# RWKV tile front: the decay product as Exp of a running sum, key norms inverted per token and head, half of the token shift on ScalarE, and sigmoids computed as Tanh

## The edit

- Shift: ScalarE writes (1 - mu) * current in 14 blocks of 128 columns (placed after level 1), and VectorE adds mu * previous in 14 `scalar_tensor_tensor` instructions; before, VectorE made three passes of 1792 columns.
- Sigmoids are computed as Tanh of half the argument. The biases go in through the activation, four blocks of 128 columns each, read straight from PSUM. One VectorE instruction makes the gate's input from its Tanh.
- Decay: a running sum on VectorE, then two Exp on ScalarE give the decay product and its inverse; before, Exp, two passes, a scan of products and a reciprocal of 512 columns.
- Key norms: the squares are made on ScalarE; four small matmuls sum them to one row for each head and token, so that root, maximum and reciprocal work on 128 columns, and four matmuls spread the result back over the channels.
- The bonus factor goes into a small constant. GpSimd builds two constant matrices at the start.

```diff
-        vecs = sb("rwkv_vectors", [P, 6, 4])
-        mu = sb("mu", [P, NB])
+        vecs = sb("rwkv_vectors", [P, 9, 4])
+        mu, mu1 = sb("mu", [P, NB]), sb("one_minus_mu", [P, NB])
+        bonus = sb("bonus_ones", [P, 4, 2])
+        to_heads = sb("channels_to_heads", [P, 4, P])
+        from_heads = sb("heads_to_channels", [P, 4, P])
...
-                if sample:
-                    for n in range(NB):
-                        ins = nc.vector.tensor_tensor(shv[:, n], prev[:, n], cur[:, n], ALU.subtract)
-                else:
-                    ins = nc.vector.tensor_tensor(shv, prev, cur, ALU.subtract)
-                link(ins)
-                link(nc.vector.tensor_tensor(sh[:], sh[:], bc(mu[:], P), ALU.mult))
-                if sample:
-                    for n in range(NB):
-                        ins = nc.vector.tensor_tensor(shv[:, n], shv[:, n], cur[:, n], ALU.add)
-                else:
-                    ins = nc.vector.tensor_tensor(shv, shv, cur, ALU.add)
+                dve.wait_ge(half_mixed, t + 1)
+                for n in range(NB):
+                    ins = nc.vector.scalar_tensor_tensor(shv[:, n], prev[:, n], mu[:, n:n + 1], shv[:, n], ALU.mult,
+                                                         ALU.add)
                 link(ins)
                 dve.nop().then_inc(mixed, 1)
                 dve.nop().then_inc(x_used, 1)
 
-            def lora_sums(t):
-
-                link = chain(fch, 1 + FCH * t + 3)
-                dve.wait_ge(lora_out, t + 1)
-                nc.vector.tensor_tensor(g4(dec[:]), g4(ps[:, 3, :]), bc(vecs[:, 0, :], P), ALU.add)
-                link(nc.vector.tensor_tensor(g4(rate[:]), g4(ps[:, 7, :]), bc(vecs[:, 1, :], P), ALU.add))
-                dve.nop().then_inc(lora_used, 1)
-                link(nc.vector.tensor_tensor(g4(kk[:]), sh[:, 4:8, :], bc(vecs[:, 2, :], P), ALU.mult))
-                link(nc.vector.tensor_tensor(t1[:], kk[:], kk[:], ALU.mult))
-                dve.nop().then_inc(kk_sq, 1)
-
-            def keys(t):
+            def gate_input(t, u):
+
+                link = chain(fch, 1 + FCH * t + 1)
+                dve.wait_ge(lora_in, t + 1)
+                link(nc.vector.tensor_scalar(low[:, u, 1, :], low[:, u, 1, :], 0.5, 0.5, ALU.mult, ALU.add))
+
+            def decay_sums(t, sample):
+
+                link = chain(fch, 1 + FCH * t + 2)
+                dve.wait_ge(sig, t + 1)
+                link(nc.vector.tensor_scalar(dec[:], dec[:], 1.0, None, ALU.add))
+                link(nc.vector.tensor_tensor_scan(sums[:], notfirst[sample][:], dec[:], 0.0, ALU.mult, ALU.add))
+                dve.nop().then_inc(summed, 1)
+
+            def invert_norms(t):
+
+                link = chain(fch, 1 + FCH * t + 4)
+                dve.wait_ge(nrm_root, t + 1)
+                link(nc.vector.tensor_scalar(rn[:], rn[:], 1e-12, None, ALU.max))
+                link(nc.vector.reciprocal(rn[:], rn[:]))
+                dve.nop().then_inc(rn_ready, 1)
+
+            def channel_values(t, u, sample):
                 link = chain(fch, 1 + FCH * t + 6)
-                k = sh[:, 4:8, :]
-
-                dve.wait_ge(nrm_root, t + 1)
-                link(nc.vector.tensor_scalar(t2[:], t2[:], 1e-12, None, ALU.max))
-                link(nc.vector.reciprocal(t2[:], t2[:]))
-                link(nc.vector.tensor_tensor(kk[:], kk[:], t2[:], ALU.mult))
-
-                dve.wait_ge(sig, t + 1)
-                link(nc.vector.tensor_tensor(g4(t1[:]), g4(rate[:]), bc(vecs[:, 3, :], P), ALU.mult))
-                link(nc.vector.tensor_tensor(g4(t1[:]), g4(t1[:]), bc(vecs[:, 5, :], P), ALU.add))
-                link(nc.vector.tensor_tensor(k, k, g4(t1[:]), ALU.mult))
-
-            def channel_values(t, u, sample):
-                link = chain(fch, 1 + FCH * t + 12)
                 r, k = sh[:, 0:4, :], sh[:, 4:8, :]
                 size = DS if sample else CHUNK
 
+                dve.wait_ge(nb_ready, t + 1)
+                for q in range(4):
+                    cols = slice(P * q, P * q + P)
+                    ins = nc.vector.scalar_tensor_tensor(kk[:, cols], sh[:, 4 + q, :], vecs[:, 2, q:q + 1],
+                                                         ps[:, 7, cols], ALU.mult, ALU.mult)
+                link(ins)
+                dve.wait_ge(rates_ready, t + 1)
+                nc.vector.tensor_tensor(k, k, g4(t2[:]), ALU.mult)
+                krv = kr[:, u, :, 0, :]
                 dve.wait_ge(decays, t + 1)
-                link(nc.vector.tensor_tensor(t1[:], dec[:], notfirst[sample][:], ALU.mult))
-                link(nc.vector.tensor_tensor(dec[:], dec[:], t1[:], ALU.subtract))
-                link(nc.vector.tensor_tensor_scan(W[:, u, :], t1[:], dec[:], 0.0, ALU.mult, ALU.add))
-                link(nc.vector.reciprocal(t2[:], W[:, u, :]))
-
-                krv = kr[:, u, :, 0, :]
                 nc.vector.tensor_tensor(kr[:, u, :, 1, :], r, g4(W[:, u, :]), ALU.mult)
                 link(nc.vector.tensor_tensor(krv[:, :, 1:P], g4(kk[:])[:, :, 1:P], g4(W[:, u, :])[:, :, 0:P - 1],
                                              ALU.mult))
                 for n in range(4):
                     ins = nc.vector.tensor_copy(krv[:, n, :].rearrange("p (b i) -> p b i", i=size)[:, :, 0],
                                                 g4(kk[:])[:, n, :].rearrange("p (b i) -> p b i", i=size)[:, :, 0])
-                link(ins)
-                link(nc.vector.tensor_tensor(kk[:], kk[:], rate[:], ALU.mult))
-                nc.vector.tensor_tensor(beta[:, u], g4(kk[:]), g4(t2[:]), ALU.mult)
-                nc.vector.tensor_tensor(kap[:, u], k, g4(t2[:]), ALU.mult)
+                link(nc.vector.scalar_tensor_tensor(t1[:], rate[:], 1.0, kk[:], ALU.add, ALU.mult))
+                nc.vector.scalar_tensor_tensor(beta[:, u], g4(t1[:]), 0.5, g4(growth[:]), ALU.mult, ALU.mult)
+                nc.vector.tensor_tensor(kap[:, u], k, g4(growth[:]), ALU.mult)
                 link(nc.vector.tensor_tensor(g4(rk[:, u, :]), r, k, ALU.mult))
-                link(nc.vector.tensor_tensor(g4(rk[:, u, :]), g4(rk[:, u, :]), bc(vecs[:, 4, :], P), ALU.mult))
                 dve.nop().then_inc(ch_ready, 1)
...
-                    lora_sums(t + 1)
+                    gate_input(t + 1, 1 - u)
                     level(t, 4)
-                    keys(t + 1)
+                    decay_sums(t + 1, after_is_sample(t))
                     level(t, 5)
+                    invert_norms(t + 1)
                     channel_values(t + 1, 1 - u, after_is_sample(t))
...
+            nc.vector.tensor_scalar(mu1[:], mu[:], -1.0, 1.0, ALU.mult, ALU.add)
+            nc.vector.tensor_tensor(bonus[:], bc(vecs[:, 4, :], 2), hone[:].rearrange(
+                "p (o n) -> p o n", o=1).broadcast_to([P, 4, 2]), ALU.mult).then_inc(fch, 1)
...
+            def half_mix(t, sample):
+
+                act.wait_ge(x_got, 16 * t + 16)
+                act.wait_ge(tr, 1 + 4 * t)
+                for n in range(NB):
+                    if sample:
+                        cur = x[:, n, :].rearrange("p (b i) -> p b i", i=DS + 1)[:, :, 1:DS + 1]
+                        to = sh[:, n, :].rearrange("p (b i) -> p b i", i=DS)
+                    else:
+                        cur, to = x[:, n, 1:P + 1], sh[:, n, :]
+                    ins = nc.scalar.activation(to, cur, ACT.Identity, scale=mu1[:, n:n + 1])
+                ins.then_inc(half_mixed, 1)
...
-                nc.scalar.activation(low[:, u, 1, :], sh[:, 13, :], ACT.Sigmoid).then_inc(lora_in, 1)
+                nc.scalar.activation(low[:, u, 1, :], sh[:, 13, :], ACT.Tanh, scale=0.5).then_inc(lora_in, 1)
+
+            def key_squares(t):
+
+                for q in range(4):
+                    ins = nc.scalar.activation(t1[:, P * q:P * q + P], sh[:, 4 + q, :], ACT.Square,
+                                               scale=vecs[:, 2, q:q + 1])
+                ins.then_inc(kk_sq, 1)
 
             def rates(t):
 
-                act.wait_ge(lora_used, t + 1)
-                nc.scalar.activation(rate[:], rate[:], ACT.Sigmoid)
-                nc.scalar.activation(dec[:], dec[:], ACT.Sigmoid).then_inc(sig, 1)
+                act.wait_ge(lora_out, t + 1)
+                for d, bank, z in ((dec, 3, 6), (rate, 7, 7)):
+                    for q in range(4):
+                        ins = nc.scalar.activation(d[:, P * q:P * q + P], ps[:, bank, P * q:P * q + P], ACT.Tanh,
+                                                   scale=0.5, bias=vecs[:, z, q:q + 1])
+                ins.then_inc(sig, 1)
                 act.wait_ge(sig, t + 1)
-                nc.scalar.activation(dec[:], dec[:], ACT.Exp, scale=-DECAY).then_inc(decays, 1)
+                for q in range(4):
+                    ins = nc.scalar.activation(t2[:, P * q:P * q + P], rate[:, P * q:P * q + P], ACT.Identity,
+                                               scale=vecs[:, 8, q:q + 1], bias=vecs[:, 5, q:q + 1])
+                ins.then_inc(rates_ready, 1)
```

(76 more changed lines are left out.)

## The program it belongs to

```python
def rwkv_branch(p_a, shift_prev, state0, lp):
    p_prev = jnp.concatenate([shift_prev, p_a[:, :-1]], axis=1)
    ps = p_a + (p_prev - p_a) * lp['rwkv_mu']
    r, k, v = ps[..., :512], ps[..., 512:1024], ps[..., 1024:1536]
    ...
    w_log = -jax.nn.softplus(-(lp['rwkv_w0'] + jnp.tanh(w_lo) @ lp['rwkv_w2'])) - 0.5
    decay = jnp.exp(-jnp.exp(w_log))          # exp(-0.6065 * sigmoid(w0 + ...))
    a = jax.nn.sigmoid(lp['rwkv_a0'] + a_lo @ lp['rwkv_a2'])
    g = jax.nn.sigmoid(g_lo) @ lp['rwkv_g2']
    kk = (k * lp['rwkv_k_k']).reshape(B, S, 8, 64)
    kk = kk / jnp.maximum(jnp.sqrt(jnp.sum(jnp.square(kk), -1, keepdims=True)), 1e-12)
    k = k * (1.0 + (a - 1.0) * lp['rwkv_k_a'])
    ...
    state, o = rwkv_scan(state0, r, decay, k, v, kk, a)
```

## The kernel as it stood

| | |
|---|---|
| time, median of 3 | 2805.17 us (2802.8 to 2809.38) |
| profiled execution, its own time | 2801.4 us |
| its span | 2799.6 us |
| busy: PE, PEld, DVE, ACT, POOL | 82%, 61%, 31%, 19%, 13% |
| RWKV stage, first shift of a tile to the last level of the sample tile | about 656 to 1244 us of the span |
| two `ACT_TABLE_LOAD` groups at L1000 and L1002, 9 each | 11.5 us each |
| two more at L1010 and L1021, 9 each | 11.5 us each |
| `RECIPROCAL` 128x512 at L809 and at L826, 8 each after the first tile's | 26.8 us each, 3353 ns of one |

### Its profile

The page is one execution under the profiler, slowest core; times in us unless marked ns, Lnnn a source line. Parts: engine busy times, 40 slices in busy tenths (PEclk is TensorE's granted clock), DMA queues, the critical chain, the costliest instruction groups (busy, mean ns, idle before and its releaser), DMA issues. The chain is left out here.

```text
span 2799.6 us, 45366 instructions
## 1 busy us (share of the span) xinstructions
PE 2286.9 (82%) x18816; PEld 1708.1 (61%) x18816; DVE 877.6 (31%) x1874; ACT 542.2 (19%) x1253; POOL 364.4 (13%) x479
## 2 busy tenths in 40 slices
PE   7989898991766666676898899998499999999990
PEld 4656565651666556553343767674388787878870
DVE  1121313034676767764211022323311111111115
ACT  1232313132232323320000112121001101011112
POOL 4000000000211111100221001101301111111115
PEclk9999999995787888997999899999599999999995
DMA  5222212101000001000814322210599999999963
GB/s 177 58 61 55 62 45 62 30 24 57 15 15 16 15 16 29 2 4 16 335 59 155 129 68 69 68 53 23 208 316 346 351 339 348 344 340 326 328 209 142
DMA packets 201937, 372.02 MB, mean 133 GB/s; under 512 B 10833, under 2 KB 92881, under 8 KB 201554
## 3 DMA queue, kind: packets, MB, share of 16 engines
q1 hardware_dynamic: 192306, 335.53, 34.0%
q0 software_dynamic: 9504, 34.61, 4.7%
HBM read 318.07 MB, written 52.04 MB: 132 GB/s over the span
## 5 line engine op out<-in xcount | busy, mean ns | idle before, releaser
L2271 PEld LDWEIGHTS pH<-gathered_T,moe_w 128*128 128x128 f32 x4096 | 461.0, 192 | 7.2 <-issue 7.2
L2271 PE MATMUL pH<-gathered_T,moe_w 128*128 128x128 f32 x4096 | 461.0, 275 | 0.0
L452 PE MATMUL ps_proj<-xT,w_block 128*128 128x384 f32 x672 | 234.4, 503 | 17.1 <-DMA xT<-in_xT_ 10.6
L2281 PE MATMUL pY<-moe_w,hidden_T 128*128 128x512 f32 x512 | 230.3, 592 | 0.0
L452 PEld LDWEIGHTS ps_proj<-xT,w_block 128*128 128x128 f32 x672 | 127.5, 195 | 117.4 <-issue 21.3
L1154 PE MATMUL ps_rwkv<-x_transposed,y_level 64*64 64x64 f32 x1376 | 76.7, 273 | 133.1 <-DVE y_level L873 133.0
L2327 DVE TENSOR_TENSOR sigmoid<-sigmoid,pH 128x512 f32<-128x512 f32 x32 | 22.0, 687 | 450.0 <-ACT sigmoid L2315 450.0
L744 POOL TENSOR_TENSOR level_n<-grams,level_masks 128x256 f32<-128x256 f32 x104 | 87.5, 862 | 500.1 <-DVE grams L881 412.7
L1154 PEld LDWEIGHTS ps_rwkv<-x_transposed,y_level 64*64 64x64 f32 x1376 | 67.9, 184 | 137.0 <-issue 98.8
L2281 PEld LDWEIGHTS pY<-moe_w,hidden_T 128*128 128x128 f32 x512 | 92.3, 190 | 91.8 <-issue 91.8
L1702 PE MATMUL pS<-h_T,mem_wq 128*128 128x128 f32 x1152 | 133.1, 278 | 10.6 <-ACT h_T L1826 10.6
(11 more groups left out here) (430 smaller groups left out, 3345.6 us busy)
## 6 DMA issues: line engine op xcount, KB each, us to landing
moe_w<-in_moe_w SPq DMA_DIRECT2D x96, 2048.0 KB, 14.4
mixT<-in_cache_mem_kT SPq DMA_DIRECT2D x8, 1024.0 KB, 6.3
cache_mem_v<-in_cache_mem_v SPq DMA_DIRECT2D x8, 1024.0 KB, 5.0
pa_tile<-pa_rows SPq DMA_DIRECT2D x8, 903.0 KB, 6.7
w_block<-in_w_in SPq DMA_DIRECT2D x14, 512.0 KB, 4.2
w_head<-in_w_in SPq DMA_DIRECT2D x12, 512.0 KB, 6.6
h<-h_rows SPq DMA_DIRECT2D x10, 512.0 KB, 3.4
xT<-in_xT_ SPq DMA_DIRECT2D x3, 1536.0 KB, 11.4
```

Of the source, the lines that this page charges most:

```text
L452: mm = nc.tensor.matmul(psP[:, 0:CH], w[:, b, k, :], xT[:, k, CH * q:CH * q + CH], start=k == 0, stop=k == KT - 1)
L2271: mm = nc.tensor.matmul(pH[:, u, z, P * n:P * n + P], w[:, u, k, P * n:P * n + P], xT[:, u, k, :], start=k == 0, stop=k == KT - 1)
L2281: mm = nc.tensor.matmul(pY[:, z, :], hT[:, u, k, :], w2[:, u, k, HALF * z:HALF * z + HALF], start=k == 0, stop=k == 3)
```

## Measured

Faster: a run takes 4.0% less time than it did.

| | before | changed |
|---|---|---|
| time, median | 2803.99 us (2801.5 to 2809.38) | 2690.73 us (2690.07 to 2694.01) |
| profiled execution, its span | 2801.4 us, 2799.6 us | 2694.01 us, 2692.2 us |
| VectorE busy, ScalarE busy | 877.6 us, 542.2 us | 757.4 us, 585.8 us |
| from a tile's first `grams` (the masking of the Gram matrices, right after a solve begins) to the next tile's, eight periods | 518.52 us | 416.17 us |

The ratio is 0.9596, with a 95% interval of 0.9579 to 0.9613: 113 us less. The profiled pair differs by 107.4 us, because the profiled execution of the changed kernel was the slowest of its four and that of before among the fastest.

A forecast was written before the change was run, and what follows sets the result against it. No engine is full; a chain of six levels sets a tile's period. Periods 80 us, first front about 10, sample shift a little, less 2 for constants: near 89 us, a few held back, giving 2719 us (2697 to 2748).

The forecast's parts named there:

- about 10 us of each of eight periods, 80 us: RWKV stage, each tile's period: level 5 earlier, TensorE's norm-spreading matmuls dearer, VectorE's closing work shorter; net about 80 us saved.
- a little more: Sample tile's token shift: a small saving beside the first front's 10 us, given no figure of its own.
- step for level 5: Level 5 ahead of the norm work: y_level near 991.5 instead of 1001.31, copies near 993.2 instead of 1003.03, 9.8 us earlier.
- One of its sources: Level 3: a table load of 1.28 us ahead of the copies goes and the shift shortens by about 2.5 us.
- a falling clock: Whole kernel: a few us held back from the sum for small instructions and the clock, granted at 0.89 in the tile read.
- putting level 5 ahead of the norm work: Levels 4 to 5: level 5 no longer waits behind the next tile's norm work on VectorE, 9.8 us earlier.
- The first front: The first tile's front, which nothing hides: about 10 us saved.
- The new constants: Constants added by the change: a cost of about 2 us.
- The matmuls that spread the norms: Four small matmuls on TensorE's chain: a cost of about 1.1 us.
- Halving the shift's work on VectorE: Token shift ahead of level 3: shorter by about 2.5 us, a part of level 5's earlier start.
- The rival that 30 small activations eat the gain: ScalarE's activations per tile and extra hand-overs land on every level, with a lower clock: 2815 us; slower given 2%.

## Afterwards

### Why the prediction was right in kind and too small

**The main cause.** The change made VectorE's work short where it sets a tile's period. From the maximum on the norms to the first step that needs the whole front (L906, `q_transposed`, before; L916 changed), VectorE worked for about 18.9 us without a break in each of eight periods, 0.75 us of it for level 5. In the changed kernel the stretch takes 8.7 us: two reciprocals of 512 columns (3.35 us each) became one of 128 columns (0.95 us) and an Exp on ScalarE, and passes over 512 columns went. Its end before, in the tile whose maximum on the norms starts at 994.47:

```profile
1013.30 0.49 DVE L906 TENSOR_TENSOR q_transposed<-ps_rwkv,khat_rho 128x128 f32<-128x128 f32 x2 [0.15 <-DVE bonus_products L840]
```

In the two traces this stretch gives 81.8 of the 102.4 us that the eight periods lost. The stretch ahead of it, from a period's first `grams` to the maximum, gives 20.5 us. What lies behind it is the same in sum.

With each part put back alone into the changed kernel, the time rose by 52 us for the decay product with its reciprocal, 24 us for the sigmoids with their table loads and bias passes, 19 us for the wide key norms and 8 us for the shift, each uncertain by about 7 us. Together they are 103 us of the 113 measured, so the parts nearly add up, though 8.8 of the 19 us are longer waits at the loop's jumps. The new place of level 5 was kept in all four kernels; putting it back into the changed kernel was not tried.

**The forecast.** It was 2719 us (2697 to 2748) from a sum of 89 us, less a few held back; measured were 2690.7 us, 113 us less than before. The direction and the place were right. The range was missed by 6 us.

**The step that failed: "about 10 us of each of eight periods, 80 us".** The term was too small: the two traces have 102.4 us there, 12.8 a period. The 22 us between come from three places:

- The term was sized on one of the fastest tiles. Its chain reached the step that needs the whole front 54.3 us after its start; the mean of the seven prompt tiles is 55.6 us. Without the waits at the loop's jumps, a prompt tile's period shrank by 11.4 us, not 10: seven times 1.4 is 10 us.
- The period that makes the sample tile's front shrank by 14.2 us, from 64.87 to 50.67: 4 us more than 10. Before, its shift had 28 small instructions and a pass of 1792 columns on VectorE, now 14 instructions; with the old shift put back this period took 5.05 us longer. The forecast had only "a little more" for it.
- The waits at the two jumps of the loop fell from 8.05 and 8.51 us to 4.11 and 4.02: 8.4 us by the traces. The forecast did not see them. With the loop written out in both kernels the gain was 114.5 us all the same, so they are part of where this trace's time went and not shown to be a reason for the gain.

On the tile that the forecast was read from, its step for level 5 came out: it put level 5's `y_level` 32.5 us after the period's first `grams`, and the changed kernel has it 31.3 to 32.6 us after it, against 42.3 before in that tile. One of its sources was misplaced. Level 3's `y_level` came 22.7 us after that period's first `grams`, and in the changed kernel, the first tile left out, it comes at 22.3 to 22.9 us, so neither the lighter shift nor the table load brought it forward there; 2.5 us are gained between level 3 and level 4, 7.4 us before and 4.9 after.

**The clock, held back in the wrong direction.** The forecast kept a few us for a falling clock. It rose: periods of the kernel before were granted 0.74 to 0.89, those of the changed one 0.85 to 0.90. What goes with that can be read in the kernel before. Two tiles go through the same steps, from the decay's bias (L796) to the maximum on the norms (L808), in 9.92 and 8.36 us:

```profile
1056.41:1066.33 9.92, 6.81 (x130) 5.69 (x130) 3.43 (x7) 6.23 (x10) 0.00 (x0) 0.83 0.06 14
1119.51:1127.87 8.36, 5.25 (x130) 4.18 (x130) 3.42 (x6) 6.23 (x10) 0.00 (x0) 1.00 0.06 14
```

VectorE and ScalarE are busy alike; TensorE is busy 1.6 us longer, and the granted clock (third number from the end) is 0.83 against 1.00, that is, 1.2 GHz for part of the stretch against 2.4 GHz throughout. Of the seven prompt tiles in the periods, three take 8.36 us at 1.00, among them the one that the forecast was sized on, and four take 9.11 to 9.92 us at 0.53 to 0.83: 5.3 us together above the three. In the changed kernel the stretch from the decay's sums to the maximum is at 1.00 in all eight tiles, as in this one:

```profile
769.79:775.17 5.38, 5.22 (x136) 4.88 (x134) 2.50 (x4) 5.35 (x13) 0.00 (x0) 1.00 0.01 3
```

So about half of the 10 us by which the prompt tiles beat the term go with the clock in this one stretch. Why the clock is lower in some tiles of the kernel before was not settled. Extra matmuls in TensorE's longest gap brought the kernel before to 0.9957 of its time, but the waits at the jumps were 9.0 us shorter in its trace, and the clock of this stretch was below 1.00 in five of the seven prompt tiles, against four.

**The order of level 5 was credited with what the lighter work did.** The forecast said that putting level 5 ahead of the norm work brings it 9.8 us earlier, and counted this as the period's gain. It did come earlier, 4.7 us after level 4 instead of 12.1. But with that reordering alone, in the kernel before, level 5 also came 6.4 us sooner and the kernel took 2819.9 us against 2808.7: VectorE had as much to do before the period could end. Whether the new order adds anything once the work behind it is small was not tried.

**The other steps.** The first front was forecast at 10 us and gave 9.7. The new constants were forecast to cost 2 us and cost nothing: GpSimd had built the two matrices at 641.8 us of the span, and VectorE waited for constants from memory until 651.8 us. The matmuls that spread the norms were forecast at 1.1 us, and VectorE waits 1.31 us for them. Halving the shift's work on VectorE was said to bring 2.5 us to level 3; put back, it costs 8 us in the whole kernel, while VectorE waited 1.4 us for TensorE behind it anyway. The rival that 30 small activations eat the gain, with a kernel at 2815 us, did not happen. 14 of them took 4.20 us in a stretch where ScalarE had been idle. The others are not free: from level 4's `y_level` to the maximum on the norms it is 7.1 us in the changed kernel, against 5.3 in the tile of the kernel before that the forecast was read from, and ScalarE works in it with no idle time.

### What to carry to other kernels

When one engine works without a break from an intermediate result to the step that closes a loop's period, count that stretch: here 6.1 us put back into it cost 5.6 us of a period, and moving level 5's turn ahead of it gained nothing by itself. Size a term on the mean of all passes and not on the one that happened to be looked at, because in this loop equal passes differ by up to 3.5 us (61.1 and 64.6 us, at granted clocks of 0.89 and 0.83) and by 7 us more at the jump. For a rise in one experiment, look at the waits at the loop's jump before giving it to the edit: here they made 8.8 of 19 us.

### What was not expected of the hardware

The wait for TensorE's first products after the loop jumps back differs from trace to trace though the work there is the same. In the profile TensorE's own idle time there is named issue, that is, time in which it waits for nothing that the profile shows. TensorE's waits around the first jump, before and changed (us in total, times, longest):

```profile
PE ps_rwkv L1177 <- issue: 6.9, 2, 4.8
```

```profile
PE ps_rwkv L1247 <- issue: 3.4, 1, 3.4
```

VectorE's wait ends with these products; before and changed:

```profile
895.97 0.69 DVE L881 TENSOR_TENSOR grams<-ps_rwkv,causal_prompt 128x512 f32<-128x512 f32 x1 [8.05 <-PE ps_rwkv L1177]
846.30 0.69 DVE L890 TENSOR_TENSOR grams<-ps_rwkv,causal_prompt 128x512 f32<-128x512 f32 x1 [4.11 <-PE ps_rwkv L1247]
```

Over the kernels run here VectorE's wait at these jumps was 3.3 to 8.8 us and fell to 0.83 us with the loop written out. Each kernel has one trace, so it is not shown whether the length belongs to the kernel or to the execution. What decides between the short and the long wait was not tried. The traces hold one difference: the instruction queue of the DMA moves 10 and 11 packets in the two periods of the kernel before that end at a jump, and 6 or 7 in each of the others; in the changed kernel, with the shorter waits, it moves 9 and 9 against 7 or 8. No run ties the packets to the wait, and with the loop written out one period of the changed kernel has 9 of them and no long wait.
